# The order of a prologue on five engines: squares and normalisation, bias copies, transposes and late constants

### Which function is being tuned?

```python
def _layer(x, c, positions, rel_bias, ...):
    mod = jax.nn.silu(c) @ ada_w + ada_b
    shift, scale, gate = jnp.split(mod, 3, axis=-1)
    h = _rms_norm(x, norm_g) * (1.0 + scale[:, None, :]) + shift[:, None, :]
    proj = h @ w_in
    # dq, dk, dv, cq, ckv, kr, g = split(proj); norms, rope (cos and sin of positions)
    ...
        bucket = _t5_bucket(positions[:, None, :] - qpos[:, :, None])
        bias = jnp.transpose(rel_bias[bucket], (0, 3, 1, 2))
        logit_d = jnp.where(allowed, einsum(dq, dk) * diff_scale + bias, NEG_INF)
    ...                                   # two attentions, lam from diff_lambda
    return x + gate[:, None, :] * ((mixed * jax.nn.silu(g)) @ w_out)
# the second block: mLSTM, short convolution, stick-breaking attention, MLP
```

### What does the change do?

Squares of all four tiles of X come ahead of the first bias copy on ScalarE, and the normalisation ahead of the copies of bias 1 and 2. TensorE does the first bias products ahead of the first modulation, and transposes X tile by tile as each is normalised (before: feature by feature, after all four), ahead of modulation 2 and bias products 2. GpSimd makes its last three steps ahead of its second root (before: behind it). The constants `tri`, `diff_lambda` and `freq` are taken out of the `early` load and loaded behind X; VectorE waits for them where it first reads one. Weight half 1 is loaded ahead of modulation weights 6 and 7.

```diff
-EARLY_COLS = (("tri", P), ("lam", 256), ("level", 4 * 32), ("freq", 32), ("place", 4), ("rel_bias", 4))
...
+N_EARLY, N_LATER = 4 * 32 + 4 + 4, P + 256 + 32
...
-    fills = ([("ada", 0), ("ada", 1), ("half", 0)] + [("ada", a) for a in range(2, N_SS)]
-             + [("half", h) for h in range(1, b_end)]
+    fills = ([("ada", 0), ("ada", 1), ("half", 0), ("ada", 2), ("ada", 3), ("ada", 4), ("ada", 5), ("half", 1), ("ada", 6),
+              ("ada", 7)] + [("half", h) for h in range(2, b_end)]
...
         pool_steps(0, 24)
         rsqrt(4)
-        pool_steps(24, 104)
+        pool_steps(24, 128)
         rsqrt(8)
-        pool_steps(104, 128)
...
+        bias_products(0)
         modulation(0)
-        bias_products(0)
         modulation(1)
         bias_products(1)
         modulation_columns(0)
+        for t in range(TT):
+            pe.wait_ge(s("xn1_ready"), t + 1)
+            for f in range(HK):
+                last = pe.transpose(bank[H1_BANK[f]][:, t * P:(t + 1) * P], X[:, t, f * P:(f + 1) * P], ident[:, :])
+                if t == TT - 1:
+                    last.then_inc(s("tr1"), 1)
+        modulation(2)
         bias_products(2)
-        modulation(2)
-        pe.wait_ge(s("xn1_ready"), 4)
-        h1_tiles(0, 4)
         bias_products(3)
...
             act.dma_start(X[:, t, :], A["x"][t * P:(t + 1) * P, :]).then_inc(s(f"tile_loaded{t}"), 16)
+        act.dma_start(later[:, :], A["later"]).then_inc(s("later_loaded"), 16)
...
         for t in range(TT):
-            if t == TT - 1:
-                bias_rows(0)
             act.wait_ge(s(f"tile_loaded{t}"), 16)
             act.activation(sq_scr[:, :], X[:, t, :], ACT.Square, accum_out=stat[:, t:t + 1]).then_inc(s("sq_in"), 1)
             act.wait_ge(s("sq_in"), t + 1)
+        bias_rows(0)
         modulation_rows(0)
-        bias_rows(1)
-        bias_rows(2)
         act.wait_ge(s("rstd_ready"), 1)
         for t in range(TT):
             act.activation(X[:, t, :], X[:, t, :], ACT.Copy, scale=rstd[:, t:t + 1]).then_inc(s("xn1_ready"), 1)
+        bias_rows(1)
         weights_hi(0)
+        bias_rows(2)
         bias_rows(3)
         modulation_rows(1)
-        bias_rows(4)
         for f in range(KT):
             if f == 4:
+                bias_rows(4)
+                modulation_rows(2)
                 weights_hi(1)
-                modulation_rows(2)
                 modulation_rows(3)
...
         lo_upto(4)
+        dve.wait_ge(s("later_loaded"), 16)
         line.mark(dve.tensor_copy(tri[:, :], tri_in[:, :]))
```

More of the change, by code:

```diff
@@ L288, in build @@
     keys_i, thr_i, pos_i = places[:, 0:SEQ], places[:, SEQ:SEQ + P], places[:, SEQ + P:]
-    begin = r("early", [P, N_EARLY])
-    tri_in, lam_row, lev, freq, place, relb = (begin[:, EARLY[n]:EARLY[n] + w] for n, w in EARLY_COLS)
+    begin, later = r("early", [P, N_EARLY]), r("later", [P, N_LATER])
+    lev, place, relb = begin[:, 0:P], begin[:, P:P + 4], begin[:, P + 4:]
+    tri_in, lam_row, freq = later[:, 0:P], later[:, P:P + 256], later[:, P + 256:]
     d4 = r("d4", [P, 4])
@@ L2592 @@
     every_row = lambda v: np.broadcast_to(v, (P, v.shape[1]))
-    shared["early"] = np.concatenate([k["tri"], every_row(f(diff_lambda).reshape(1, 256)), few_rows(k["level"]),
-                                      every_row(k["freq"]), k["place"], few_rows(f(rel_bias))], axis=1)
+    shared["early"] = np.concatenate([few_rows(k["level"]), k["place"], few_rows(f(rel_bias))], axis=1)
+    shared["later"] = np.concatenate([k["tri"], every_row(f(diff_lambda).reshape(1, 256)), every_row(k["freq"])], axis=1)
     shared = {"in_" + n: np.ascontiguousarray(a) for n, a in shared.items()}
```

### What does the profiler show before the change?

The page is one execution under the profiler, slowest core; times in us unless marked ns, Lnnn a source line. Parts: engine busy times, 40 slices in busy tenths (PEclk is TensorE's granted clock), DMA queues, the critical chain, the costliest instruction groups (busy, mean ns, idle before and its releaser), DMA issues.

```text
span 770.1 us, 9375 instructions; the slowest of 8 cores (763.7 to 770.1 us)
## 1 busy us (share of the span) xinstructions
PE 704.3 (91%) x3820; PEld 430.6 (56%) x3820; DVE 341.2 (44%) x652; ACT 226.3 (29%) x405; POOL 175.0 (23%) x87
## 2 busy tenths in 40 slices
PE   1689969999999999999998899999999999899964
PEld 0356637677887556575755465555566666543311
DVE  5766985532876658964233314011402018620000
ACT  2444304132226666661102332011110126601000
POOL 2312450211037994300223222022220000000000
PEclk9789989999999999999999899999999999999998
DMA  8969423422440451009934668768796699999995
GB/s 254 309 217 296 167 80 83 96 68 55 97 116 7 122 138 43 27 8 281 312 92 124 196 210 260 249 204 283 229 309 227 216 302 326 336 326 317 333 326 167
DMA packets 52620, 150.36 MB, mean 195 GB/s; under 512 B 3929, under 2 KB 5209, under 8 KB 52578
## 3 DMA queue, kind: packets, MB, share of 16 engines
q1 hardware_dynamic: 44480, 134.84, 57.2%
q10 hardware_dynamic: 8098, 14.93, 6.2%
HBM read 145.03 MB, written 4.46 MB: 194 GB/s over the span
## 4 chain that ended last, share of the span: by engine, by line
PE 72%; issue 11%; DVE 9%; ACT 3%; DMA 2%; POOL 1%; ACTq 1%; SPq 0%; POOLq 0%; DVEq 0%
PE psum L771 32%; PE psum L1099 10%; PE psum L998 3%; DVE steps L1990 2%; DMA raw<-in_ada_w 2%; PE psum L839 2%; PE psum L1302 2%; PE psum L1042 2%; PE psum L990 2%; PE psum L974 2%; PE psum L814 2%; PE psum L965 1%; PE psum L1282 1%; PE psum L973 1%; DVE AM L2196 1%
## 5 line engine op out<-in xcount | busy, mean ns | idle before, releaser
L676 POOL TENSOR_TENSOR rstd<-stat,neg_half 128x1 f32<-128x1 f32 (+5 forms) x17 | 29.9, 1759 | 385.1 <-DVE stat L2056 224.4
L771 PE MATMUL psum<-w_hi,h_hi 128*128 128x512 f32 (+1 forms) x256 | 105.7, 413 | 4.1 <-DVE h_lo L2019 4.1
L771 PE MATMUL psum<-w_hi,h_lo 128*128 128x512 f32 (+1 forms) x256 | 101.1, 395 | 0.0
L771 PE MATMUL psum<-w_lo,h_hi 128*128 128x512 f32 (+1 forms) x256 | 101.0, 394 | 0.0
L665 POOL TENSOR_TENSOR w_lo<-raw,w_hi 128x2048 fp32r<-128x2048 f32 x11 | 50.2, 4561 | 132.9 <-DVE w_hi L1919 132.9
L771 PEld LDWEIGHTS psum<-w_hi,h_hi 128*128 128x128 f32 x256 | 48.8, 191 | 25.8 <-issue 14.0
L771 PEld LDWEIGHTS psum<-w_hi,h_lo 128*128 128x128 f32 x256 | 49.0, 191 | 10.4 <-issue 1.0
L771 PEld LDWEIGHTS psum<-w_lo,h_hi 128*128 128x128 f32 x256 | 48.8, 191 | 10.6
L1990 DVE TENSOR_SCALAR steps<-keys,thr 128x512 bf16<-128x512 f32 x112 | 53.4, 551 | 2.4 <-PE psum L839 2.4
L1903 DVE TENSOR_TENSOR w_lo<-raw,w_hi 128x2048 fp32r<-128x2048 f32 (+1 forms) x12 | 26.9, 2244 | 54.1 <-ACT w_hi L1505 54.1
L1099 PE MATMUL psum<-raw,h_own 128*64 128x512 f32 x208 | 49.2, 602 | 0.0
(11 more groups left out here) (461 smaller groups left out, 1264.7 us busy)
## 6 DMA issues: line engine op xcount, KB each, us to landing
raw<-in_w_in SPq DMA_DIRECT2D x43, 1024.0 KB, 8.8
raw<-in_ada_w SPq DMA_DIRECT2D x12, 1024.0 KB, 12.3
raw<-in_w_out SPq DMA_DIRECT2D x7, 1024.0 KB, 8.3
slot_pe<-in_w_in SPq DMA_DIRECT2D x7, 1024.0 KB, 11.1
bias_scratch<-bias_out ACTq DMA_DIRECT2D x16, 256.0 KB, 4.3
raw<-in_w_sc_proj SPq DMA_DIRECT2D x4, 1024.0 KB, 9.9
bias<-bias_scratch ACTq DMA_DIRECT2D x12, 256.0 KB, 3.3
slot_h_end<-in_w_in SPq DMA_DIRECT2D x3, 1024.0 KB, 10.8
```

The lines of the kernel that those rows point to most:

```text
L676: pool.tensor_tensor(rstd[:, a:a + n], stat[:, a:a + n], neg_half[:, 0:n], ALU.pow).then_inc(s("rstd_ready"), 1)
L771: last = pe.matmul(out, lhs, rhs, start=(i == 0 and k == 0 and a == 0), stop=(i == c["halves"] - 1 and k == HK - 1 and a == 2))
```

### How fast was the old version?

| what | value |
| --- | --- |
| median time | 768.0 us (767.82 to 853.22, 3 runs) |
| profiled execution: its own time, span of its slowest core | 772.27 us, 770.1 us |
| spans of all cores | 763.7 to 770.1 us |
| TensorE busy | 704.3 us, 91% |
| VectorE, ScalarE, GpSimd busy | 341.2, 226.3, 175.0 us |
| TensorE busy, in the stretches 35 to 47, 100 to 120, 140 to 160 us | 8.50 of 12, 13.38 of 20, 20.00 of 20 us |
| granted clock in the stretches 30 to 35, 47 to 55, 55 to 62 us | 0.50, 0.63, 1.00 |

### What was predicted before the run?

TensorE was taken as bound by a chain of waits ahead of the first large product; about 7 us there plus about 2 us at the GpSimd step give 768 - 9 = 759 us, between 754 and 765.5.

### Did it help?

The kernel now needs 0.69% less time.

The changed kernel takes 764.4 us (median of all its runs). Fast runs alone are compared, medians 763.5 us now and 768.5 us before: its time is 0.9931 of the kernel before, 95% interval 0.9911 to 0.9952, some 5.3 us, or 0.7%, faster, where 9 us were forecast. The profiled execution took 763.49 us on the clock of the runs, with a span of 761.6 us on its slowest core. The profiled execution of before was a long one (772.27 us beside a median of 768), so the two spans lie further apart than the times do, and what follows goes by points of the traces that all eight cores have.

A forecast was written before the change was run, and what follows sets the result against it.

The forecast's parts named there:

- the order around X: Ahead of the first large product: X normalised at about 23.8 to 28.1 us instead of 30.51 to 34.78; net about 7 us.
- The transposes: TensorE's transposes of X: three quarters hide under the normalisation, so they end near 29 us instead of 38.5.
- the modulation and bias products that now come behind them: TensorE, behind the transposes of X: modulation 2 and bias products 2 now come there, costing about 2.5 us, an estimate.
- the loads move with it: Weight loads: half 1 goes into the slot that the earlier low part of half 0 frees, so loads come earlier too.
- a cold clock: TensorE: gaps keeping about six groups of twelve products cold lose 13 us against 9 won, about 772 us; slower given 0.02.
- GpSimd's steps ahead of its second root: TensorE's later wait for a GpSimd step, got at 106.48 us: with the step ahead of the root, about 2 us saved.
- VectorE's seven steps of that group: At the later GpSimd wait: these bind instead, 7 x 0.551 = 3.9 us from about 100.4 us.
- The gains do last to the end: Rest of the kernel: TensorE is nearly full and loads follow its progress, so the 9 us last to the end.

### Why was the prediction right in direction and too large in size?

**The main cause of the gain, as forecast, is the order around X.** ScalarE normalised X behind three bias copies and now does so at once, and the transposes of three of the four tiles hide under it. On the mean of the eight cores the first large product starts at 38.3 us instead of 47.6 us. With this order alone put back it started at 46.5 us, and the kernel kept only 0.3% (ratio 0.9969) of the 0.7% (0.9931). The forecast took about 7 us for this step; it measured 9.3 us, of which 8.2 us went with this order put back and 1.1 us stayed. Two terms were mis-sized. The transposes ended 10.8 us earlier (at 27.9 instead of 38.7 us) where 9.5 were forecast, and the modulation and bias products that now come behind them cost 1.4 us instead of 2.5. From the transposes to the products of modulation 3 the granted clock was 1.00 on every core, where it had been 0.51 to 1.00 before.

**The step that failed: "the loads move with it".** The forecast held that half 1 is loaded into a slot that is freed earlier, so that the loads follow the engines and take nothing from the gain. Half 1 itself does: it landed at 43.8 us instead of 53.2 us (means over the cores, here and below). But the new list puts it in front of modulation weights 6 and 7, which TensorE needs first. Weights 7 were issued 6 us earlier (33.1 instead of 39.1 us) and yet landed 1.3 us later (51.4 instead of 50.1 us), behind half 1 in a load stream that has no gap left: its slices are nearly full from 3 us to 66 us, while before it thinned out near 40 us and paused near 52 us. On every core the products of modulation 7 then waited 1.35 to 2.7 us for their weights, and when VectorE read the second modulation columns, which it needs for the second half of h, the 9.3 us had shrunk to 4.1 us (59.5 us instead of 63.6). With the list of loads alone put back, weights 7 landed at 49.4 us, that wait shrank to under 0.4 us, the columns were read at 56.3 us, and the kernel took 0.9885 of before instead of 0.9931: the list costs 0.46% of the time, some 3.5 us, and without it the gain is 8.8 us, close to the 9 us that were forecast.

**The price is the wait and, behind it, the clock, about half each.** Of the 5.2 us that the lead lost, 2.5 us are TensorE's waits for modulation weights 6 and 7, and 2.2 us stand behind them: from the end of modulation 7 to the reading of the columns pass 6.6 us, where the same work took 4.4 us before and on core 3, the one core whose clock did not fall. The last 0.5 us lie between the two. The windows of three cores of the changed kernel, 55 to 60 us (us, busy us of PE, PEld, DVE, ACT and POOL with counts, granted clock, DMA share, GB/s), in this order core 2, core 3 and core 4:

```profile
55.00:60.00 5.00, 5.00 (x17) 4.57 (x17) 0.00 (x0) 0.00 (x0) 0.00 (x0) 0.50 1.00 327
```

```profile
55.00:60.00 5.00, 5.00 (x33) 4.67 (x33) 2.33 (x7) 2.65 (x4) 0.00 (x0) 1.00 0.98 315
```

```profile
55.00:60.00 5.00, 5.00 (x29) 4.66 (x29) 1.38 (x6) 1.66 (x3) 0.00 (x0) 0.88 0.99 309
```

Core 2 had stood idle 1.52 us in front of modulation 6 and 2.10 us in front of modulation 7, with 1.06 us of products between. Its clock fell to 0.50 (1.2 GHz) within the second wait, it did 17 products in these 5 us, and its second columns were read at 62.4 us. Core 3 had waited 0.56 and 1.77 us, kept 1.00 (2.4 GHz), did 33, and read them at 56.6 us, only 0.3 us later than the mean of the run with the old list. But core 4 had waited least, once for 1.35 us, and its clock still stood at 0.50 for 3.4 us, from 52.8 us on. So the length of the waits does not tell how long the clock stays low, and what else decides it stays open. That the waits bring the fall is shown: with the list put back, and the waits for weights 7 under 0.4 us, the clock stayed at 1.00 in this stretch on all eight cores. The forecast named a cold clock as its strongest way to be wrong, but as a loss of 13 us through gaps among the products; a load was not on its list, and the clock took 3.7 us on the worst core. The Trainium skill, "TensorE: Matmul & The Clock Gate", section "Loop structure matters more than you think", gives a long wait for a DMA between every two matmuls as what sends the engine cold. The trace agrees on seven cores of eight, with granted clocks of 0.50 to 0.88 in this stretch, and there the waits were short and few.

**GpSimd's steps ahead of its second root: the release was right, one term was mis-sized and two were missing.** The step does come free of the root, and TensorE's wait shrinks on the cores from 6.96 to 5.50 us: 1.46 us where about 2 us were forecast. The forecast let VectorE's seven steps of that group bind, at their mean of 0.551 us, 3.9 us in all. They do bind (the last ends at 101.55 us, and the products start at 101.66), but take 2.85 us, as the same seven had in the kernel before; the mean over all 112 steps was the wrong row. Against that the moved steps of GpSimd now run beside VectorE's work ahead of the root. GpSimd, then VectorE in the changed kernel, then the same VectorE operations in the kernel before:

```profile
88.86 6.03 POOL L688 TENSOR_SCALAR steps<-keys,thr 128x512 bf16<-128x512 f32 x2 [2.77 <-PE psum L835]
```

```profile
92.81 0.57 DVE L2044 TENSOR_SCALAR lim_c<-lim_c 128x4 f32<-128x4 f32 x1
93.41 0.68 DVE L2045 TENSOR_TENSOR lam_t<-later 128x64 f32<-128x64 f32 x1
...
94.26 0.29 DVE L2048 TENSOR_REDUCE lam<-lam_t 128x2 f32<-128x128 f32 x1
...
98.70 2.85 DVE L1990 TENSOR_SCALAR steps<-keys,thr 128x512 bf16<-128x512 f32 x7
```

```profile
95.24 0.17 DVE L2043 TENSOR_SCALAR lim_c<-lim_c 128x4 f32<-128x4 f32 x1
95.44 0.23 DVE L2044 TENSOR_TENSOR lam_t<-early 128x64 f32<-128x64 f32 x1
...
95.84 0.29 DVE L2047 TENSOR_REDUCE lam<-lam_t 128x2 f32<-128x128 f32 x1
...
100.28 2.85 DVE L1990 TENSOR_SCALAR steps<-keys,thr 128x512 bf16<-128x512 f32 x7
```

Two small operations grow from 0.17 to 0.57 us and from 0.23 to 0.68 us under GpSimd's steps. It is not the tile of late constants that one of them now reads: with the old GpSimd order alone put back they took 0.17 and 0.23 us again, from the same tile. In sum VectorE reaches the mean squares that the root takes 37.9 us behind the second columns instead of 36.0 us, and 36.0 us with the old GpSimd order put back (on the cores whose clock was full at the columns). So 3.4 us of release less 1.9 us of slower VectorE leave the 1.46 us. The Trainium skill, "SBUF — State Buffer", section "Who interferes with whom", lets VectorE's `tensor_scalar` in its two-port modes and its operations with two inputs in SBUF contend with GpSimd for a port pair, and on this chip its reductions never. The trace agrees in part: the reduction took 0.29 us under GpSimd's step and 0.29 us without, but a second product of 128x64 elements took 0.21 us under that step and 0.22 us without.

Of the 1.46 us only about 0.4 us reach the latent products, those with the normalised latents, which need that root. In both kernels the granted clock falls to 0.50 within this wait, and behind the shorter wait it stayed there for 5.3 us instead of 3.2 us (means over the cores). The same work from these bias products to the latent products then took 28.1 us instead of 27.1 us.

**The gains do last to the end, as forecast.** 4.1 us at the second columns and 4.5 us at the latent products (128.8 instead of 133.3 us) stand beside some 5.3 us in the time. In each of the three runs that undid a part, the time also gained 0.6 to 1.4 us more than the latent products; no run here explains it.

**The sum, corrected.** 9.3 us at the first large product, less 5.2 us at the wait for modulation weights 7 and the clock behind it, plus 0.4 us at the GpSimd step between the second columns and the latent products, makes 4.5 us there. Of the 5.2 us, the order of the list accounts for 3.2 to 3.7 us by the run that undid it; in that run 1.4 us of the lead were still lost at the columns (8.7 us at the first large product, 7.3 us there), with half 1 as the load that ScalarE waited for. Whether placing the copy of the last modulation row ahead of that half would save them was not tried. That as much as 5.3 of the 9 us came is in part luck: the first step gave 2.3 us more than forecast, which hid as much of the loss at the loads.

### What carries over to other kernels?

Where an engine is let go earlier, ask first when the data for its next three or four steps will land: in a load stream without gaps an earlier issue need not land earlier (here 6 us earlier landed 1.3 us later), and the order in the list decides who waits. Put first what the earliest waiting engine needs, and re-read the list after each change to the order of the engines; the list of this change did no harm with the old order around X. Price a short wait of TensorE with the clock behind it, and work moved to GpSimd with the VectorE work that it will run beside.

### What did the runs show of the hardware that was not expected?

Single waits of TensorE as short as 1.35 us were followed by a granted clock of 0.50, for 3.4 us on that core and for up to 13.7 us on the core that had waited 1.52 and 2.10 us, while a core that had waited 0.56 and 1.77 us stayed at 1.00. Behind a wait that was 1.46 us shorter, later on, the clock stayed at 0.50 for 5.3 us instead of 3.2 us, and about 1 us of the saving was lost again. A VectorE operation on 128 x 4 elements took 0.57 us instead of 0.17 us under a GpSimd step on 128 x 512 elements, on all eight cores.
